# Norms moved into the output projection, and start-up loads chained, in a hybrid decoder layer

**Trace summary.** The page is one execution under the profiler, slowest core; times in us unless marked ns, Lnnn a source line. Parts: engine busy times, 40 slices in busy tenths (PEclk is TensorE's granted clock), DMA queues, the critical chain, the costliest instruction groups (busy, mean ns, idle before and its releaser), DMA issues.

```text
span 1363.4 us, 17747 instructions; the slowest of 8 cores (1354.0 to 1363.4 us)
## 1 busy us (share of the span) xinstructions
PE 1093.7 (80%) x5501; PEld 514.9 (38%) x5584; DVE 600.3 (44%) x917; ACT 488.1 (36%) x891; POOL 206.2 (15%) x202
## 2 busy tenths in 40 slices
PE   0668788568778587676965777899999989999998
PEld 0223333223233276664432222344444433444444
DVE  1374656384575598787322623632221114222111
ACT  0656645025565466554004668221111013111100
POOL 0032323002343323333000000000000000001000
PEclk9999999778898798878986799999999999999999
DMA  6523320302200220000726000225356661444752
GB/s 111 158 67 97 101 70 5 62 1 43 42 11 11 29 39 1 2 2 1 247 52 102 0 1 1 45 49 93 62 82 111 116 140 31 78 77 69 118 120 81
DMA packets 47947, 86.21 MB, mean 63 GB/s; under 512 B 3184, under 2 KB 12656, under 8 KB 47856
## 3 DMA queue, kind: packets, MB, share of 16 engines
q0 software_dynamic: 26560, 47.52, 21.5%
q1 hardware_dynamic: 21296, 37.55, 9.4%
HBM read 121.56 MB, written 8.39 MB: 95 GB/s over the span
## 4 chain that ended last, share of the span: by engine, by line
PE 60%; DVE 15%; ACT 11%; issue 8%; DMA 6%; POOL 0%; ACTq 0%; DVEq 0%; SPq 0%; another core or an unknown queue 0%; POOLq 0%
PE ps L268 58%; ACT arena L279 10%; DVE arena L291 7%; DVE arena L282 6%; DMA arena<-pos 2%; PE ps L271 2%; DMA arena<-w_ckv_t 1%; DVE arena L297 1%; DMA arena<-xT 1%; DMA arena<-arena 1%; DMA arena<-w_in_t 1%; POOL arena L282 0%; ACTq L164 0%; DVEq L164 0%; ACT L279 0%
## 5 line engine op out<-in xcount | busy, mean ns | idle before, releaser
L268 PE MATMUL ps<-arena 128*128 128x512 bf16 (+3 forms) x5225 | 1075.7, 360 | 231.0 <-ACT arena L279 79.7
L268 PEld LDWEIGHTS ps<-arena 128*128 128x128 bf16 x5308 | 496.5, 103 | 804.9 <-issue 369.4
L279 ACT ACTIVATE arena<-ps 128x256 bf16<-128x256 f32 (+4 forms) x474 | 235.6, 516 | 461.5 <-PE ps L268 398.9
L282 DVE TENSOR_TENSOR arena<-ps,arena 128x512 f32<-128x512 f32 (+2 forms) x256 | 196.0, 782 | 199.8 <-PE ps L268 182.2
L279 ACT ACTIVATE arena<-arena 128x512 f32<-128x512 f32 (+4 forms) x279 | 170.5, 650 | 217.3 <-PE ps L268 88.3
L282 POOL TENSOR_TENSOR arena<-arena 32x512 f32<-32x512 bf16 (+2 forms) x152 | 172.1, 1134 | 390.3 <-DVE arena L291 146.8
L282 DVE TENSOR_TENSOR arena<-arena,ps 128x512 bf16<-128x512 f32 x88 | 60.4, 687 | 237.0 <-PE ps L268 234.2
L282 DVE TENSOR_TENSOR arena<-arena 128x256 bf16<-128x256 bf16 (+5 forms) x237 | 133.0, 578 | 44.5 <-ACT arena L279 25.1
L291 DVE SCALAR_TENSOR_TENSOR arena<-ps,arena 128x512 bf16<-128x512 f32 (+1 forms) x100 | 73.7, 737 | 161.9 <-ACT arena L279 161.9
L291 DVE SCALAR_TENSOR_TENSOR arena<-arena 128x512 bf16<-128x512 f32 (+3 forms) x142 | 101.5, 768 | 54.2 <-ACT arena L279 52.8
L279 ACT ACTIVATE arena<-ps,arena 128x512 f32<-128x512 f32 (+2 forms) x133 | 88.6, 678 | 79.3 <-PE ps L268 51.9
(11 more groups left out here) (11 smaller groups left out, 6.3 us busy)
## 6 DMA issues: line engine op xcount, KB each, us to landing
arena<-w_gu_t POOLq DMA_DIRECT2D x22, 1024.0 KB, 8.4
arena<-xT SPq DMA_DIRECT2D x8, 2048.0 KB, 11.7
arena<-w_d_t POOLq DMA_DIRECT2D x8, 1408.0 KB, 16.8
arena<-xT SPq DMA_DIRECT2D x8, 1024.0 KB, 17.1
outT<-arena SPq DMA_DIRECT2D x32, 256.0 KB, 3.0
arena<-w_in_t POOLq DMA_DIRECT2D x6, 1024.0 KB, 9.3
arena<-arena SPq DMA_DIRECT2D x80, 32.0 KB, 1.9
arena<-w_out_t POOLq DMA_DIRECT2D x2, 1024.0 KB, 13.1
```

The source lines that it names most:

```text
L268: P.op("pe", lambda e: e.matmul(out, lhsT=lhsT, rhs=rhs, start=start, stop=stop), r, w)
L279: P.op("act", lambda e: e.activation(out=out, in_=in_, func=func, **kw), r, w)
L282: P.op(eng, lambda e: e.tensor_tensor(out=out, in0=in0, in1=in1, op=op), r, w)
```

**Starting point.**

| | before |
|---|---|
| time, median of 2 runs | 1438.73 us (1363.06 to 1514.41) |
| the profiled execution's own time | 1364.99 us |
| its span, slowest core | 1363.4 us |
| spans of the 8 cores | 1354.0 to 1363.4 us |
| busy PE / VectorE / ScalarE / GpSimd | 1093.7 / 600.3 / 488.1 / 206.2 us |
| chain that ended last | PE 60%, DVE 15%, ACT 11%, issue 8%, DMA 6% |

**Computes.**

```python
h = h + parallel_mixer(rms_norm(h, mix_norm_g), ...)      # w_in, dilated attention + pooling, w_out
h = h + memory_cross_attention(rms_norm(h, cross_norm_g), rms_norm(mem, mem_norm_g), ...)
h = h + swiglu_ffn(rms_norm(h, ffn_norm_g), w_gate_up, w_down)

def rms_norm(x, g):
    y = x * lax.rsqrt(jnp.mean(x * x, axis=-1, keepdims=True) + EPS)
    return y * g

def memory_cross_attention(hn, mem_n, w_cq, w_ckv, ...):   # 4 heads of 128, 256 memory tokens
    q = rms_norm(hn @ w_cq) ; k, v = split(mem_n @ w_ckv) ; k = rms_norm(k)
    return softmax(q k^T) v @ w_co
```

**Patch.** Five edits. At the start the second weight load waits for the first, and the second x block for the first. In the key/value stage the squares of the x norms of blocks 1 to 7 run on GpSimd as a product, those of block 0 stay on ScalarE. In the output projection the norm of token block tb-1 for cross-attention is issued in slices between the eight output tiles of block tb, and that of the last block behind the projection. The memory's load is issued ahead of the projection, and its norm runs ahead of the barrier. The norms of the cross-attention stage are gone from behind it.

```diff
         WLOAD(wbuf[1], w_in_d[1], [("wbuf", 1)])
-        WLOAD(wbuf[0], w_in_d[2], [("wbuf", 0)])
+        P.dma("pool", lambda e: e.dma_start(out=wbuf[0], in_=w_in_d[2], max_dma_last_dim=4096), [("wbuf", 1)], [("wbuf", 0)])
...
-        for b in range(2):
-            DMA("sp", xst[b].rearrange("p (k t) -> p k t", k=8), xT_v[:, :, 512 * b:512 * b + 512], (), [("xst", b)])
+        DMA("sp", xst[0].rearrange("p (k t) -> p k t", k=8), xT_v[:, :, 0:512], (), [("xst", 0)])
+        DMA("sp", xst[1].rearrange("p (k t) -> p k t", k=8), xT_v[:, :, 512:1024], [("xst", 0)], [("xst", 1)])
...
-        def rms_steps(src_kc, dst_kc, gcol0, srckeys, tagdst, bank=RMS_BANK):
+        def rms_steps(src_kc, dst_kc, gcol0, srckeys, tagdst, bank=RMS_BANK, sq_eng="act"):
...
-                    ACT(rsq[kc % 4], src_kc(kc), AF.Square, srckeys, [("rsq", kc % 4)])
+                    if sq_eng == "act":
+                        ACT(rsq[kc % 4], src_kc(kc), AF.Square, srckeys, [("rsq", kc % 4)])
+                    else:
+                        TT(sq_eng, rsq[kc % 4], src_kc(kc), src_kc(kc), ALU.mult, srckeys, [("rsq", kc % 4)])
...
-                             [("xst", b % 2)], lambda kc, b=b: ("xn", b, kc))
+                             [("xst", b % 2)], lambda kc, b=b: ("xn", b, kc), sq_eng=("pool" if b >= 1 else "act"))
...
+        DMA("sp", memf.rearrange("p (k t) -> p k t", k=8), memT.rearrange("(k p) t -> p k t", p=128), (), ["memf"])
+
+        def hn_steps(tb):
+            return rms_steps(lambda kc, tb=tb: hT[:, kc * TOK + tb * 512: kc * TOK + tb * 512 + 512],
+                             lambda kc, tb=tb: hn[:, kc * TOK + tb * 512: kc * TOK + tb * 512 + 512], C_CROSS,
+                             [("hT", oc, tb) for oc in range(8)], lambda kc, tb=tb: ("hn", kc, tb))
+
+        RORDER = [0, 1, 2, 3, 8, 9, 10, 11, 4, 5, 6, 7, 12, 13, 14, 15] + list(range(16, 25))
...
-        for tb in range(4):
+        for tb in range(5):
+            pend = []
+            if tb >= 1:
+                st_ = hn_steps(tb - 1)
+                pend = [st_[k_] for k_ in RORDER]
+            if tb == 4:
+                for f in pend:
+                    f()
+                break
             for oc in range(8):
...
+                lo, hi_ = (len(pend) * oc) // 8, (len(pend) * (oc + 1)) // 8
+                for f in pend[lo:hi_]:
+                    f()
+        for kc in range(8):
+            ACT(rsq[kc % 4][:, 0:256], memf[:, kc * 256:(kc + 1) * 256], AF.Square, ["memf"], [("rsq", kc % 4)])
+            MM(psb[7][:, 0:256], ones, rsq[kc % 4][:, 0:256], kc == 0, kc == 7, [("rsq", kc % 4), "ones"], [("ps", 7)])
+        ACT(rsd[:, 0:256], psb[7][:, 0:256], AF.Ln, [("ps", 7), "cols_eps"], ["rsd"], bias=col(C_EPS), scale=1.0 / D)
+        ACT(rsd[:, 0:256], rsd[:, 0:256], AF.Exp, ["rsd"], ["rsd"], scale=-0.5)
+        for kc in range(8):
+            STT(memn[:, kc * 256:(kc + 1) * 256], memf[:, kc * 256:(kc + 1) * 256], col(C_MEM + kc), rsd[:, 0:256],
+                ALU.mult, ALU.mult, ["memf", "rsd", "cols"], ["memn"])
         P.barrier()
...
-        DMA("sp", memf.rearrange("p (k t) -> p k t", k=8), memT.rearrange("(k p) t -> p k t", p=128), (), ["memf"])
-        for kc in range(8):
-            s = sqb[kc % 2]
...
-        for tb in range(4):
-            rms_block(lambda kc, tb=tb: hT[:, kc * TOK + tb * 512: kc * TOK + tb * 512 + 512],
-                      lambda kc, tb=tb: hn[:, kc * TOK + tb * 512: kc * TOK + tb * 512 + 512], C_CROSS,
-                      [("hTall", tb)], lambda kc, tb=tb: ("hn", kc, tb), tb, ps_bank=7)
```

More of the change, by code:

```diff
@@ L775, in mix_src @@
             return pooled[:, (kc - 4) * TOK + tb * 512:(kc - 4) * TOK + tb * 512 + 512], ("pooled", kc - 4, tb)
-        n_ = 0
-        for tb in range(4):
+        hn = view(R_C, 8 * TOK, BF16)
+        memf = view(R_E, 8 * 256, F32)
+        memn = view(R_E + 8 * KB, 8 * 256, BF16)
+        DMA("sp", memf.rearrange("p (k t) -> p k t", k=8), memT.rearrange("(k p) t -> p k t", p=128), (), ["memf"])
[4 more added lines that the diff above has]
+        RORDER = [0, 1, 2, 3, 8, 9, 10, 11, 4, 5, 6, 7, 12, 13, 14, 15] + list(range(16, 25))
+        n_ = 0
+        for tb in range(5):
[7 more added lines that the diff above has]
+                break
             for oc in range(8):
@@ L787, in _build_program_inner @@
                 TT("dve", hv, psb[bank][:, :], hv, ALU.add, [("ps", bank), ("hT", oc, tb)], [("hT", oc, tb)])
+                lo, hi_ = (len(pend) * oc) // 8, (len(pend) * (oc + 1)) // 8
[9 more added lines that the diff above has]
+                ALU.mult, ALU.mult, ["memf", "rsd", "cols"], ["memn"])
         P.barrier()
         stop_here(6, [(hT, 8192)])
-        hn = view(R_C, 8 * TOK, BF16)
         qcT = view(R_D, 4 * TOK, BF16)
         ocT = view(R_D + 16 * KB, 4 * TOK, BF16)
-        memf = view(R_E, 8 * 256, F32)
-        memn = view(R_E + 8 * KB, 8 * 256, BF16)
         kcT = view(R_E + 12 * KB, 4 * 256, BF16)
```

**Forecast.** Bounds differed by place: the x load at the start, a chain of latencies with no full engine in key/value, norms and an exposed weight load at the join. 1363 - 1.5 - 1 - 5.5 = 1355 us, range 1342 to 1372.

**Effect.** New time over old: 1.021, so slower.

The changed kernel takes 1393.7 us (median), the kernel before 1366.7 us; the ratio is 1.021, with a 95% interval of 1.018 to 1.024. It is slower by about 2%, where a time within 2% of the old one, on the faster side, was the forecast. In some runs the cores of one die are slower for a reason outside the kernel, and these runs are left out of all ratios.

The account below looks back on a forecast made before the run.

Parts of the forecast that it names:

- the key/value chain: Key/value stage: moving eight squares a block from ScalarE to GpSimd wins and loses about as much, minus 1 us over seven blocks.
- The rival that the prediction named: Key/value stage: eight squares fill GpSimd for the 24 us block, some 5 us lost each, 1391 us; over 2% slower 0.07.
- The start-up loads: Start: loading the first x block alone shortens the squares' 1.56 us wait, returning at most about 1.5 us.
- The part at the output projection: Join with cross-attention: three norm blocks hide under the projection, queries start at 763.1 instead of 766.1; together 5.5 us gained.
- The barrier's delay: Ahead of cross-attention: added matmuls 5.7 us, fourth norm block 12.0 and memory norm's tail 5.7 move the barrier to 728.8.
- The reading that most of the hidden norms comes back as a bare weight load: Behind the barrier: most of the 33 us of norms leaving their place return as an exposed weight load, which took 21.2 us.

**Why the prediction was wrong.**

The main cause of the measured outcome: the squares of the x norms, moved from ScalarE to GpSimd, run at the same time as the last operations of each key/value block on VectorE and hold them up, by 3.3 us a block, and PE, which waits for these operations, then runs some 2.5 us of each block slower. With this edit alone in the kernel before, the time went from 1365.5 to 1401.9 us. With the same squares on GpSimd but made to wait for the last of those VectorE operations, it was 1367.1 us. With four such products a block that nothing reads, and all squares on ScalarE, it was still 1391.3 us. With the squares back on ScalarE and the rest of the change kept, it was 1358.5 us. So it is the overlap that costs, neither GpSimd's capacity nor late results.

The step that failed is the one that said the key/value chain would "win and lose about as much: minus 1 us over seven blocks". This edit alone measured plus 36 us. The forecast took GpSimd's products as work beside the chain, since GpSimd was idle for most of the block, and asked only whether their results come in time. It did not ask what VectorE does in the moment they run. The dependencies allow the first four squares of a block as soon as its x block has landed and GpSimd is free. That is just when VectorE ends the previous block, and these operations release PE. In the changed kernel the 32-partition add there showed 3.18 us instead of 0.68 and the two operations behind it 2.18 instead of 1.39. That is 3.3 us a block from the add's start to the end of the second (2.0 to 5.3 us), in six blocks: some 20 of the 36 us.

The rest, some 16 us, is almost all PE's. Held back, it sat idle ahead of a new block 3.8 us in one and 5.4 us in the next, instead of 2.2, and ran the 33 matmuls of the first in 10.14 us at a granted clock of 0.72 (1.2 GHz for part of the stretch), against 7.61 us at 1.00 (2.4 GHz) in a block of the kernel before. With the products made to wait, the three such stretches looked at were at 1.00 again, so this part too goes back to the overlap. That the longer gap lowers the clock fits these traces, but it is not shown. The clock was not varied by itself; the kernel before, too, had one block at 0.81 behind a gap of 2.2 us; and in the first of the two blocks the 15 matmuls ahead of the gap already took 5.08 us instead of 3.40.

The row that should have warned was in the trace of the kernel before. GpSimd's rotation product, 32x512, took 1.15 us when VectorE was idle and 2.8 us when three normalising operations of VectorE ran beside it:

```profile
92.60 2.06 DVE L291 SCALAR_TENSOR_TENSOR arena<-arena 128x512 bf16<-128x512 f32 x3
...
92.87 2.81 POOL L282 TENSOR_TENSOR arena<-arena 32x512 f32<-32x512 bf16 x1 [1.33 <-DVE arena L282]
```

The prediction used the mean of the two, 2.0 us, as a price of work. It is a sign of two engines in each other's way. The Trainium skill, page "SBUF — State Buffer", section "Who interferes with whom", says that a VectorE instruction with two SBUF inputs contends with a GpSimd instruction that reads SBUF, that the port the two share is an exclusive lock for which the order of issue decides who waits, and that a VectorE instruction with at most one SBUF input, outside its two-port modes, is not touched. The traces agree: the add and the normalising operations, with two SBUF tensors, were held, and one that read PSUM kept its 0.75 us under running products. How long the hold would last, over three squares in a row, they show and that section does not say. By its rule the forecast could have seen a hold coming.

The rival that the prediction named, GpSimd so full at 2.0 us a product that each block loses 5 us, gave 1391 us, close to the 1393.7 measured. Its mechanism was another: it expected a GpSimd full for 24 us, with the rotation and the rms matmuls waiting. GpSimd was busy 16.4 of 29.5 us, and letting the squares come later cost 1.6 us in all (1365.5 to 1367.1). Its closeness is luck: the right size for a wrong reason. The 0.07 given to a time over 2% slower was too low all the same.

The start-up loads, made to wait for one another, were forecast to give back up to 1.5 us. On the profiled core the wait for x became shorter (1.56 to 0.78 us), but the small loads of the positions ahead of it took 1.4 us longer, and the first squares came at 40.63 us instead of 39.52. Over the eight cores the wait was gone on six, where seven had waited before, and the work ahead of it began up to 3 us later; in the mean the squares were done 0.5 us earlier. So the wait was removed as forecast, and what it gave was mostly lost again ahead of it, which the forecast had at nothing. Why the position loads got slower was not tested.

The part at the output projection, with three norm blocks hidden under it and the fourth and the memory's norm bare ahead of the barrier, was forecast right in mechanism and close in size: 5.5 us gained. Measured were 7.4 us between the loads of `hT` and the first query, and with only the squares put back the whole change gave 1358.5 us, ratio 0.995 (0.994 to 0.997), a gain of 7.0. The barrier's delay was forecast at 23.4 us and measured 24.3 us; the weight load, which used to share its time with the memory's load, took 18.0 us instead of 21.2. The reading that most of the hidden norms comes back as a bare weight load holds: the chain of the changed kernel still passes 17.0 us through that load, against 20.3 before, and PE waited 5.7 us for its second half alone. Without the squares the forecast of 1355 us would have been 3.5 us off.

**What to carry to other kernels.**

Before work goes to an idle GpSimd, ask not only whether its results come in time but which VectorE instructions with two SBUF operands run in that moment; if they release the next stage, hold the GpSimd work back with a dependency until they are done (one more read key took 36 us of loss down to under 2). A helper engine's instruction with two quite different durations in the trace is the sign to look for (here 1.15 and 2.8 us), and the engine that was held here showed as busy, not as waiting. When norms are hidden under a matmul stage, see what they used to hide in their old place: here it was a weight load that starts only behind the barrier.

**What the runs showed of the hardware.**

VectorE was held for longer than one GpSimd instruction. In the changed kernel four squares start on GpSimd at 108.44, 109.44, 110.44 and 111.43 us, without a gap. The add started at 108.83 us, under the first of them, and ended at 112.01, 0.54 us behind the end of the third (111.47). So it did not get in at the first two boundaries, but at the third, and the fourth square then took 1.48 us where the three before it took 1.03. Why it was the third is not shown. With products 0.14 us apart, VectorE got in behind each one. The sum of VectorE's busy time rose by 19.9 us over the kernel (600.3 to 620.3) with the same 917 instructions, which is six blocks at 3.3 us; an engine's busy time at an equal instruction count is thus a quick test for this.

The chain of waits gives GpSimd 0% of the changed kernel's span, as it did before, although its products cause the whole loss. At the tail shown, 2.98 us of the held add stand in the chain as "issue", in the kernel before 0.48 us.

GpSimd's square of a 128x512 f32 block took 1.04 us (mean of 48, squares behind the tail), less than its rotation product over only 32 partitions, 1.15 us.

Stages that the change does not touch moved by up to 5 us from one profiled execution to another. With the squares alone on GpSimd the loads of `hT` at the end of attention came 32.6 us late and the end 36.8 us late. In the changed kernel the loads came 43.5 us late, of which the key/value stage accounts for 38.5.
